# The final norm moved beside the last expert, residual tiles read ahead, and ten bf16 weight copies in place of fourteen, in an eight-core hybrid block

## What was changed

- **Copies.** `PRE` becomes 3, 6, 9, 12, 15, 18, 20, 23, 25, 28: ten units. Five copies stay ahead of the delta rule, five are in it, after t = 3, 5, 8, 10 and 13, and none at the start of stage 3. Units 4, 5, 7, 8 and so on are loaded as f32.
- **Stage 3.** Eight buffers `HX` hold residual tiles; SP reads eight tiles at the start and tile t + 8 right after the store of tile t. The sum still goes to `HB`. The bf16 rows have four buffers (`XB`) in place of two. Of the weights only units 0 and 1 of gate and up are issued ahead of the tiles; unit 2 follows when the last residual sum is made, and unit 2 of down after the last stores.
- **Final norm.** After expert 14's scatter has landed, SP reads all 16 tiles of `h` into 16 buffers. ACT squares tiles 0 to 9 between its silu instructions of expert 15 (blocks 10 to 13, and after block 15), DVE scales tiles 0 to 2 there, and the rest follows expert 15. Expert 15 is not scattered with an add: POOL gathers its 256 rows of `h` (`HR`), DVE adds `YS`, the 256 rows are normed as two tiles 16 and 17, and POOL scatters them over `out` once the 16 plain tiles are stored.

The core of the diff:

```diff
@@ buffers @@
+        HX = [view(OFF_A + 32 * K + i * 4 * K, [128, D], F32) for i in range(8)]
-        XB = [view(OFF_F + 20 * K + i * 2 * K, [128, D], BF16) for i in range(2)]
+        XB = [view(o_, [128, D], BF16) for o_ in (OFF_F + 20 * K, OFF_F + 22 * K, OFF_D + 12 * K, OFF_D + 14 * K)]
+        HT = [view(o_ + i * 4 * K, [128, D], F32) for o_ in (OFF_A + 32 * K, OFF_C) for i in range(8)]
+        HR = view(OFF_E, [128, 2, D], F32)
@@ act_moe @@
+                    if e_ == E - 1 and 10 <= fc < 14:
+                        for tc in (2 * (fc - 10), 2 * (fc - 10) + 1):
+                            act_final_sq(e, tc)
+                    if e_ == E - 1 and fc == 13:
+                        act_final_rt(e, 0)
+                if e_ == E - 1:
+                    act_final_sq(e, 8)
+                    act_final_sq(e, 9)
+        def act_final_sq(e, tc):
+            n = tc + tc // 8
+            if tc < 16:
+                e.wait_ge(HT_IN[tc][0], HT_IN[tc][1] + 16)
...
@@ dve_stage3 @@
-                    e.wait_ge(XIN[tc % 4], 64 + 16 * (tc // 4 + 1))
+                    e.wait_ge(HX_IN[tc % 8], (64 if tc % 8 < 4 else 0) + 16 * (tc // 8 + 1))
+                    if tc >= 4:
+                        e.wait_ge(H_ST[tc % 4], 16 * (tc // 4))
...
@@ dve_final @@
+            for tc in range(3, 8):
+                dve_final_tile(e, tc)
+            e.wait_ge(S["e_rows0"], 288)
+            e.wait_ge(S["e_ys"], 2 * E)
+            e.wait_ge(S["e_yd"], 2 * E)
+            for jc in range(2):
+                e.tensor_tensor(out=HR[:, jc, :], in0=HR[:, jc, :], in1=YS[:, jc, :], op=ALU.add).then_inc(S["fn_v"], 1)
+            dve_final_rs(e, 1)
+            for tc in range(8, 16):
+                dve_final_tile(e, tc)
+            dve_final_rs(e, 2)
+            for tc in (16, 17):
+                dve_final_tile(e, tc)
@@ pool_stage3, pool_moe @@
-            for u in (1, 2):
-                load_gu(e, u)
+            load_gu(e, 1)
...
+            e.wait_ge(S["op_h"], 32)
+            load_gu(e, 2)
...
+            e.wait_ge(S["sc_rows"], 32 * (E - 1))
+            e.wait_ge(S["e_tr"], 2 * E)
+            for jc in range(2):
+                e.indirect_dma_start(out=HR[:, jc, :], out_offset=None, in_=h_d[:, :], in_offset=bass.IndirectOffsetOnAxis(ap=idx[:, E - 1, jc:jc + 1], axis=0)).then_inc(S["e_rows0"], 16)
+            e.wait_ge(S["fn_v"], 23)
+            e.wait_ge(S["o_st0"], 256)
+            for jc in range(2):
+                e.indirect_dma_start(out=out_d[:, :], out_offset=bass.IndirectOffsetOnAxis(ap=idx[:, E - 1, jc:jc + 1], axis=0), in_=HR[:, jc, :], in_offset=None).then_inc(S["sc_rows"], 16)
@@ sp_all @@
+            e.wait_ge(S["sc_rows"], 32 * (E - 1))
+            for tc in range(NTC):
+                if tc == 8:
+                    e.wait_ge(S["e_h"], 8 * (NU - 1))
+                e.dma_start(out=HT[tc][:, :], in_=h_d[tc * 128:(tc + 1) * 128, :]).then_inc(HT_IN[tc][0], 16)
+            for tc in range(NTC):
+                e.wait_ge(S["fn_v"], (2 if tc < 8 else 5) + tc)
+                e.dma_start(out=out_d[tc * 128:(tc + 1) * 128, :], in_=HT[tc][:, :]).then_inc(S["o_st0"], 16)
@@ copies @@
-PRE = list(range(5, 2 * E, 2))
+PRE = [3, 6, 9, 12, 15, 18, 20, 23, 25, 28]
-PRE_AT = [("x", 0), ("p", 3), ("p", 7), ("p", 8), ("z", 0)] + [("d", t) for t in (2, 4, 5, 7, 8, 10, 12, 13)] + [("o", 0)]
+PRE_AT = [("x", 0), ("p", 3), ("p", 7), ("p", 8), ("z", 0)] + [("d", t) for t in (3, 5, 8, 10, 13)]
```

More of the change, by code:

```diff
@@ L291, in build_nc @@
         H_ST = [S["st_h%d" % i] for i in range(4)]
-        X_ST = [S["st_x%d" % i] for i in range(2)]
+        X_ST = [S["st_x0"], S["st_x1"], S["o_st1"], S["fn_nw"]]
         P8 = exps[:, :, :].rearrange("p a b -> p (a b)")[:, 0:256]
@@ L1037, in act_moe, with act_final_rt @@
                     e.activation(out=YS[:, jc, 0:512], in_=pf(2 * jc), func=AF.Identity, scale=gate[:, e_, jc:jc + 1]).then_inc(S["e_ys"], 1)
-        def act_final(e):
-            for tc in range(NTC):
-                e.wait_ge(H_LD[tc % 4], 16 * (tc // 4 + 1))
-                if tc >= 2:
-                    e.wait_ge(OST[tc % 2], 16 * (tc // 2))
-                if tc >= 1:
-                    e.wait_ge(S["fn_act"], 2 * tc)
-                    e.wait_ge(S["fn_v"], 2 * tc)
-                e.activation(out=OTL[tc % 2][:, :], in_=HL[tc % 4][:, :], func=AF.Square, accum_out=small[:, 8:9]).then_inc(S["fn_act"], 1)
-                e.wait_ge(S["fn_act"], 2 * tc + 1)
-                e.activation(out=small[:, 9:10], in_=small[:, 8:9], func=AF.Sqrt, bias=epsc[:, :], scale=1.0 / D).then_inc(S["fn_act"], 1)
+        def act_final_sq(e, tc):
+            n = tc + tc // 8
+            if tc < 16:
+                e.wait_ge(HT_IN[tc][0], HT_IN[tc][1] + 16)
+                if tc == 0:
+                    e.wait_ge(S["e_dn"], 240)
+                src = HT[tc][:, :]
+            else:
+                e.wait_ge(S["fn_v"], 10 + tc - 16)
+                src = HR[:, tc - 16, :]
+            if n > 0:
+                e.wait_ge(S["fn_act"], n)
+            e.activation(out=JUNKS[tc % 2][:, :], in_=src, func=AF.Square, accum_out=FSS[:, tc:tc + 1]).then_inc(S["fn_act"], 1)
+        def act_final_rt(e, part):
+            n = (8, 17, 20)[part]
+            cs = (slice(0, 8), slice(8, 16), slice(16, 18))[part]
+            e.wait_ge(S["fn_act"], n)
+            e.activation(out=FSR[:, cs], in_=FSS[:, cs], func=AF.Sqrt, bias=epsc[:, :], scale=1.0 / D).then_inc(S["fn_act"], 1)
+        def act_final(e):
+            for tc in range(10, 16):
+                act_final_sq(e, tc)
+            act_final_rt(e, 1)
+            act_final_sq(e, 16)
+            act_final_sq(e, 17)
+            act_final_rt(e, 2)
         def dve_front(e):
@@ L1274, in dve_stage3 @@
                         e.wait_ge(S["op_mm"], 2 * tc + half + 1)
-                        e.tensor_tensor(out=HB[tc % 4][:, hs], in0=pf(2 * (tc % 2) + half), in1=HB[tc % 4][:, hs], op=ALU.add).then_inc(S["op_h"], 1)
+                        e.tensor_tensor(out=HB[tc % 4][:, hs], in0=pf(2 * (tc % 2) + half), in1=HX[tc % 8][:, hs], op=ALU.add).then_inc(S["op_h"], 1)
                 if tc >= 3:
@@ L1333, in dve_topk @@
                 e.wait_ge(H_ST[i], 64)
-            for i in range(2):
-                e.wait_ge(X_ST[i], 128)
+            for i in range(4):
+                e.wait_ge(X_ST[i], 64)
         def dve_vals(e):
@@ L1385, in dve_moe @@
                             dve_list(e, e_ + 2)
+                    if e_ == E - 1 and fc == 14:
+                        dve_final_rs(e, 0)
+                        dve_final_tile(e, 0)
+                    if e_ == E - 1 and fc == 15:
+                        dve_final_tile(e, 1)
+                        dve_final_tile(e, 2)
                 e.wait_ge(S["e_dn"], 16 * e_ + 16)
@@ L1612, in pool_moe @@
             e.wait_ge(S["n2_bf"], 16)
-            for u in (0, 1, 2):
+            for u in (0, 1):
                 load_dn(e, u)
@@ L1616, in pool_moe @@
                 e.wait_ge(H_ST[i], 64)
-            for i in range(2):
-                e.wait_ge(X_ST[i], 128)
+            for i in range(4):
+                e.wait_ge(X_ST[i], 64)
+            load_dn(e, 2)
             pool_rows_in(e, 0)
@@ L1653, in sp_all @@
                 e.dma_start(out=XT4[tc % 4][:, :], in_=x_d[tc * 128:(tc + 1) * 128, :]).then_inc(XIN[tc % 4], 16)
[L1655 to L1667 removed]
+            for d_ in range(2):
+                e.wait_ge(S["do_acc%d" % d_], 80)
+                e.wait_ge(S["ds_b%d" % d_], 16)
+                e.wait_ge(S["ds_o%d" % d_], 16)
@@ L1668, in sp_all @@
+            for t1 in range(8):
+                e.dma_start(out=HX[t1][:, :], in_=x_d[t1 * 128:(t1 + 1) * 128, :]).then_inc(HX_IN[t1], 16)
+                if t1 == 0:
+                    e.dma_start(out=NWBC2[:, :], in_=nw_d[1]).then_inc(S["nw_in"], 16)
+            for tc in range(NTC + 1):
+                if tc < NTC:
                     e.wait_ge(S["op_h"], 2 * tc + 2)
                     e.dma_start(out=h_d[tc * 128:(tc + 1) * 128, :], in_=HB[tc % 4][:, :]).then_inc(H_ST[tc % 4], 16)
+                    t1 = tc + 8
+                    if t1 < NTC:
+                        e.dma_start(out=HX[t1 % 8][:, :], in_=x_d[t1 * 128:(t1 + 1) * 128, :]).then_inc(HX_IN[t1 % 8], 16)
```

66 lines of the change are left out of this document (25 added, 41 removed).

## What the kernel has to compute

```python
xn   = rmsnorm(x, w0)
qkv, z, ab, u = split(xn @ w_in)                     # 2576 columns
q, k, v = heads(silu(conv5(qkv)))                    # 4 heads of 128
o    = delta_rule(q, k, v) + reversed_delta_rule(..) # chunks of 64, a state per head
o    = rmsnorm(o) * silu(z);  p = pooled_means(u) @ pool_w * scale
h    = x + concat(o, p) @ w_out
hn   = rmsnorm(h, w1);  probs = softmax(hn @ router_w)
for e in range(16):                                  # each expert takes its 256 best tokens
    gate, idx = top_k(probs[:, e], 256)
    y = (silu(hn[idx] @ wg[e]) * (hn[idx] @ wu[e])) @ wd[e]
    h[idx] += gate * y
out  = rmsnorm(h, w2)
```

## Where the time went without the edit

| | us |
|---|---|
| Three runs: median (lowest, highest) | 2311.3 (2306.75, 2316.69) |
| Profiled execution, its own time | 2317.25 |
| Span of its slowest core (core 4) | 2315.7 |
| PE busy | 1551.4 (67%) |
| DVE busy | 862.8 (37%) |
| ACT busy | 644.9 (28%) |
| POOL busy | 466.6 (20%) |

### Profiler output for the unedited kernel

One profiled execution on the slowest core, in us unless ns is written; L12 is line 12 of the kernel. 1 busy time (PEld: TensorE's weight loads), 2 busy tenths in 40 slices (PEclk: granted clock), 3 DMA queues, 4 the chain that ended last, 5 costly groups with the idle time before them and its releaser, 6 DMA issues.

```text
span 2315.7 us, 40587 instructions; the slowest of 8 cores (2257.3 to 2315.7 us)
## 1 busy us (share of the span) xinstructions
PE 1551.4 (67%) x15254; PEld 1133.0 (49%) x15377; DVE 862.8 (37%) x1848; ACT 644.9 (28%) x1298; POOL 466.6 (20%) x446
## 2 busy tenths in 40 slices
PE   1666867876777876567429668776666787666660
PEld 1322436765666766344327445554444555444440
DVE  2699655654554655423442111111111122111114
ACT  4568543432333333223112111111111111111113
POOL 1244023333233424201101111111111111111000
PEclk9987989999888897778659888888888988787785
DMA  8999997479999799799977999999999999999937
GB/s 191 114 105 117 104 106 79 54 88 106 110 108 109 93 111 104 126 184 231 200 131 117 202 200 203 220 227 221 220 221 205 196 206 221 223 220 220 213 90 259
DMA packets 135790, 373.51 MB, mean 161 GB/s; under 512 B 6832, under 2 KB 13872, under 8 KB 132016
## 3 DMA queue, kind: packets, MB, share of 16 engines
q0 software_dynamic: 118464, 322.09, 86.8%
q1 hardware_dynamic: 17136, 48.81, 6.9%
HBM read 541.96 MB, written 125.83 MB: 288 GB/s over the span
## 4 chain that ended last, share of the span: by engine, by line
PE 50%; another core or an unknown queue 14%; issue 11%; DVE 9%; DMA 8%; ACT 6%; POOL 2%; SPq 1%; DVEq 0%; ACTq 0%; POOLq 0%
PE ps L750 18%; PE ps L730 10%; DMA arena<-x 6%; PE ps L579 5%; DVE arena L1083 3%; PE ps L585 3%; PE ps L361 2%; PE ps L540 1%; PE ps L415 1%; DMA out<-arena 1%; PE ps L476 1%; PE ps L717 1%; DVE arena L1398 1%; DVE selb L1311 1%
## 5 line engine op out<-in xcount | busy, mean ns | idle before, releaser
L750 PE MATMUL ps<-arena 128*128 128x256 bf16 x4096 | 537.2, 290 | 275.3 <-DVE arena L1377 226.1
L750 PEld LDWEIGHTS ps<-arena 128*128 128x128 bf16 x4096 | 421.2, 104 | 392.2 <-issue 288.8
L1377 DVE TENSOR_TENSOR arena<-arena,ps 128x256 bf16<-128x256 f32 x256 | 107.6, 421 | 510.5 <-ACT arena L1029 510.5
L730 PE MATMUL ps<-arena 128*128 128x512 bf16 x929 | 243.9, 384 | 6.4 <-issue 1.7
L1029 ACT ACTIVATE arena<-ps 128x256 f32<-128x256 f32 x256 | 96.8, 385 | 500.3 <-PE ps L750 498.9
L579 PE MATMUL ps<-arena 64*64 64x128 f32 (+1 forms) x2560 | 166.9, 270 | 38.9 <-issue 25.0
L361 PE MATMUL ps<-arena 128*128 128x512 bf16 x498 | 136.4, 431 | 59.2 <-ACT arena L804 34.5
L579 PEld LDWEIGHTS ps<-arena 64*64 64x64 f32 x2560 | 135.2, 145 | 55.4 <-issue 51.0
L1390 DVE TENSOR_SCALAR arena<-ps,gate 128x512 f32<-128x512 f32 x32 | 22.6, 747 | 343.4 <-DMA h_rows<-arena,idx 339.7
L1083 DVE SCALAR_TENSOR_TENSOR arena<-arena,cw 128x2048 f32<-128x2048 f32 x48 | 135.9, 2832 | 9.4 <-ACT arena L806 4.8
L730 PEld LDWEIGHTS ps<-arena 128*128 128x128 bf16 x1024 | 101.9, 100 | 76.5 <-issue 4.5
(11 more groups left out here) (243 smaller groups left out, 2309.1 us busy)
## 6 DMA issues: line engine op xcount, KB each, us to landing
arena<-pre_gu POOLq DMA_DIRECT2D x14, 4096.0 KB
arena<-wg POOLq DMA_DIRECT2D x18, 2048.0 KB
arena<-wu POOLq DMA_DIRECT2D x18, 2048.0 KB
arena<-wd POOLq DMA_DIRECT2D x18, 2048.0 KB, 83.3
pre_gu<-wg POOLq DMA_DIRECT2D x14, 2048.0 KB, 28.0
pre_gu<-wu POOLq DMA_DIRECT2D x14, 2048.0 KB, 46.7
pre_dn<-wd POOLq DMA_DIRECT2D x14, 2048.0 KB, 62.6
arena<-pre_dn POOLq DMA_DIRECT2D x14, 2048.0 KB, 59.7
```

What stands on the lines that cost most here:

```text
L730: op = e.matmul(pf(jc * 2 + half), HTT[:, fc, jc * 128:(jc + 1) * 128], WDN[u % 3][:, fc % 8, half * 512:(half + 1) * 512], start=(fc == 0 ...
L750: op = e.matmul(pf(hb)[:, gu * 256:(gu + 1) * 256], WGU[u % 3][:, gu, dc, (fc % 8) * 128:(fc % 8 + 1) * 128], XG[e_ % 2][:, dc, :], start= ...
L1377: e.tensor_tensor(out=HTT[:, fc, :], in0=SGs[fc % 2][:, :], in1=pf(4 + fc % 2)[:, 256:512], op=ALU.mult).then_inc(S["e_ht"], 1)
```

## Measured

Run time went down by 3.2%.

The changed kernel takes 2235.2 us (median of four runs, 2229.0 to 2251.5) beside 2312.9 for the kernel before on the same chip. The ratio is 0.968, 95% interval 0.961 to 0.976. The forecast was 2240 and a range of 2212 to 2290. The profiled execution has a span of 2239.5 us on its slowest core, 76.2 less than before. Some runs are slower as a whole, with the cores of one die at a lower clock: ratios leave them out, medians count them, and x1, x5, x7 and x10 have one each.

What follows compares the result with a forecast made beforehand. Weight transfers were taken to bound the experts, with copies slowing the delta rule. Terms -58 - 42 + 75 - 46 = -71 gave 2246 us profiled and 2240 for the median; range 2212 to 2290.

Steps and rivals of the forecast that it cites:

- A: Experts: f32 loads get dearer when more run at once; at 45 us a unit, 2358 us; chance 0.07.
- B: Delta rule: slow iterations come from clock or heads, not copies; gain 10 in place of 58, 2288 us; chance 0.09.
- C: Stage 3 stays bound by shared transfers; gain 12 in place of 42, 2270 us; chance 0.11.
- D: End: ACT's waits hold PE as long as the norm saves; 79 to 106 for 60, 2259 to 2286; chance 0.10.
- E: End: weights' stream ends early enough for real overlap; 35 in place of 60, 2215 us; chance 0.03.
- Delta rule, -58: Delta rule: three fewer copies, 174 us of DMA time at 0.32, plus two POOL stalls, save 58 us; bounds 50 to 67.
- Stage 3, -42: Stage 3: without its copy and unit 2, residuals eight tiles ahead, saves 42 us; bounds 12 to 50.
- PE's row: Stage 3: PE's own work, 103.75 us over 14 tiles, sets 7.4 us per tile, saving 44 us.
- The lower bound, 12: Stage 3: weights keep their transfer share, units 0 and 1 take 110 us, so only 12 us are saved.
- Unit 2 behind the tiles, covered: Before the experts: unit 2 and three down units, 65 us, hide beside top-k's 83, 18 us to spare.
- Experts, +75: Experts: four more f32 units at 18.7 us each add 75 us, as the queue has no gap; bounds 68 to 88.
- End, X + 60, a gain of 46: Final norm begins at X, when the weights' stream ends; DVE's tiles lead to X + 60 for 106; bounds 55 to 79.

Runs made afterwards that it cites:

- x1: The kernel before with only the change's ten-copy lists (old stage 3 buffers, old final norm): 2289.0 us, ratio 0.990.
- x5: The changed kernel with all final-norm squares and tiles moved behind expert 15's last scaling: ratio 0.965 to the kernel before.
- x7: The changed kernel with seven copies in the delta rule in place of five: 2230.3 us, ratio 0.962 to the kernel before.
- x10: The changed kernel with seven copies in the delta rule, run again beside the changed kernel on one chip: 2216.6 us, ratio 0.960.
- x6: The changed kernel with its five delta-rule copies in iterations 3, 4, 5, 6 and 7, each right after the other: 2276.8 us, ratio 0.980.
- after: The changed kernel itself, with the whole change against the kernel before, in its profiled execution: span 2239.5 us; median of four runs 2235.2 us.
- x3: The kernel before with only stage 3's new buffers and late unit 2, all 14 copies kept: 2304.0 us, ratio 0.996.
- x4: The changed kernel with no copy in the delta rule, only the five ahead of it: 2252.4 us, ratio 0.974 to the kernel before.

## Afterwards

### Why the prediction was right, and where not

- **Sum and median.** Forecast -71, measured on the profiled slowest core -76.2; the median 2240 against 2235. It was within the range of the forecast's own case, and A to E didn't happen. But the sum is nearer than its parts: in the medians of cores the four terms missed by -8, -6, +2 and +7 us, which in part is luck.
- **Delta rule, -58.** Measured -62 on the slowest core (first gate load at 896.1 after 957.7), -66 in the median of cores, within the bounds of 50 to 67. The 26 us, and no long stand of POOL, came as stated. What failed is the price as a constant. I took 0.32 us per us of DMA time from single iterations; over whole kernels it is 83 / 5 = 16.6 us a copy (0.29) for spaced ones, 563.0 - 459.9 = 103 for seven, 14.7 each, and 149 / 8 = 18.6 in the kernel before. The stands of POOL, sized at 4 us by one iteration, cost some 20 in x6. The two errors lie on opposite sides, so that the 58 came out near by luck.
- **Stage 3, -42.** First store to last, -44.6 on the slowest core; from first gate load to first gather it is -41.7 there, -48 between the stores in the median. PE's row gave the period to the decimal (7.4), and that is luck in part: PE's own work fell to 94.27 us in 105, some 6.6 a tile, at a granted clock of 0.89 in place of 0.82, and standing for ACT filled the rest. The lower bound, 12, was not reached, but not because units 0 and 1 were short: their last part landed at 996.4, 100 us after the first was issued, where the bound had 110, and only four stores of `h` came behind it. In that time the stores of `h` were issued every 7.6 us all the same. Eight tiles were read ahead, and a store landed up to 34 us after its issue, which the four buffers nearly cover. The two queues in those 90 us of after, POOL's and SP's, from 905 to 995 (packets, MB, share of the engines' time):

```profile
q0 software_dynamic: 4009, 8.08, 57.8%
q1 hardware_dynamic: 4162, 13.17, 46.6%
```

The Trainium skill ("DMA: Bandwidth & Descriptors", Queues, rings and completion order) states that a DMA engine takes turns, packet by packet, between queues with work. The trace agrees in number, 4009 packets to 4162, but SP's carry 62% of the bytes. So the step from the rule to the price of 12 failed: every other packet was enough for the tiles. The new waits, priced at nothing with 30 us of cover, are there (23.9 us of DVE's), and PE's idle time of 10.7 us in the window bounds what they can cost.
- **Unit 2 behind the tiles, covered.** In after the first expert starts 9.7 us after the gathers, as before. In x3, with one copy more in the queue, it did not: 19 us late. The 18 us to spare were too many: the transfers took 63.8 us for the 65 of the sum (issued at 1023.8, landed at 1087.6), but the first gather came 71.7 us after their issue and not 83, so that 7.9 us were to spare on the slowest core and 3.6 to 8.6 on the eight.
- **Experts, +75.** Measured +77 in the median of cores, 19.4 per unit for the 18.7 of the sum; on the slowest core +69, from the first gather to the last packet of the weights (1199 to 2208 before, 1096 to 2174 after). "The queue has no gap" was wrong in one place: 24 us at the start (DMA share 0.06 from 1103 to 1127), while unit 3 waits for its slot. The kernel before has the same gap, so the sum didn't feel it. Three units (two f32, one bf16) with half again an expert's rows are 108.0 us apart (loads of bf16 units at 1284.62 and 1392.62), due 2 x 38.8 + 20.1 + 1.5 x 7.1 = 108.3.
- **End, X + 60, a gain of 46.** By the weights' last packet it is X + 65.5 on the slowest core, and the gain 42 (39 in the median). The step that failed is "the norm begins when the stream ends": the reads are issued 5 us later, behind the scatter. From their issue on it is 60.0, with misses that cancel, which is luck. Two table loads of 1.28 us around the root (row at 2199.62) and ACT's order put the last scaling 28 us after the issue, not 26, and DVE's end at 2230.5, 51 us in place of 48. The scatters then waited 1.8 us more, for the store of the last plain tile, a wait that the sum did not have. Against that, their issues took 2.3 us for 3.4, and they landed 5.0 us after the second issue where 8.65 were set. Rival D's fear, that ACT holds PE, is real in the rows (PE idle 6.3 us at 2187), and x5 shows that it costs nothing against squares that stand later. The sum's reason, that DVE and not PE leads to the end, is borne out by it, but the path runs from DVE's last plain tile through its store, and not through DVE's last tiles.
- **Rival B** (clock or heads, not the copies) falls with x4: without copies the same iterations run at a clock of 1.00. But a part of it is true in another place: 37 of the 86 us lost are matmuls at a lower granted clock, which the copies bring about.
